# Expert weights, output weights and modulation chunks reordered in the second layer

**Profiler page.** One profiled execution on the slowest core, in us unless ns is written; L12 is line 12 of the kernel. 1 busy time (PEld: TensorE's weight loads), 2 busy tenths in 40 slices (PEclk: granted clock), 3 DMA queues, 4 the chain that ended last, 5 costly groups with the idle time before them and its releaser, 6 DMA issues. The chain is left out here.

```text
span 1574.2 us, 17267 instructions
## 1 busy us (share of the span) xinstructions
PE 1455.1 (92%) x6306; PEld 735.2 (47%) x6306; DVE 758.2 (48%) x1740; ACT 280.1 (18%) x579; POOL 120.5 (8%) x107
## 2 busy tenths in 40 slices
PE   6999999987898999889999998899889997999987
PEld 2544644443344444633333333765767874433332
DVE  4197554785778982531112123683676664211112
ACT  3201111421222210311111111210232202000000
POOL 0000010001011210010000001000001220000000
PEclk9999999999999999989999999999999998999999
DMA  9420123212335560489999986413323577999996
GB/s 374 182 94 27 54 107 107 81 54 79 109 132 194 187 238 29 161 304 406 407 410 417 409 352 237 182 67 124 131 107 134 210 271 305 424 419 421 422 421 245
DMA packets 49330, 355.57 MB, mean 226 GB/s; under 512 B 5568, under 2 KB 5952, under 8 KB 21984
## 3 DMA queue, kind: packets, MB, share of 16 engines
q1 hardware_dynamic: 41936, 330.79, 53.6%
q0 software_dynamic: 4016, 14.24, 2.5%
q10 hardware_dynamic: 3296, 9.44, 1.6%
HBM read 343.88 MB, written 10.56 MB: 225 GB/s over the span
## 5 line engine op out<-in xcount | busy, mean ns | idle before, releaser
L1161 PE MATMUL ps<-hT,ring 128*128 128x512 f32 (+1 forms) x1344 | 453.2, 492 | 4.5 <-ACT n_ L1798 3.0
L1161 PEld LDWEIGHTS ps<-hT,ring 128*128 128x128 f32 x1344 | 254.6, 192 | 178.4 <-issue 155.6
L1454 PE MATMUL ps<-ring,m 128*64 128x512 f32 x624 | 279.5, 600 | 10.4 <-ACT m L1881 3.5
L1454 PEld LDWEIGHTS ps<-ring,m 128*64 128x64 f32 x624 | 82.5, 138 | 184.7 <-issue 173.7
L2178 DVE SCALAR_TENSOR_TENSOR spare<-ring,crow 128x1024 bf16<-128x1024 f32 x120 | 157.3, 1311 | 4.2
L1174 PE MATMUL ps<-ring,hT 128*128 128x512 f32 (+1 forms) x352 | 125.1, 515 | 0.0
L1945 POOL TENSOR_TENSOR wide<-wide,gates 128x512 f32<-128x512 f32 (+1 forms) x48 | 74.2, 1547 | 407.2 <-DVE gates L2355 407.2
L1456 PE MATMUL ps<-n_,m 128*64 128x512 f32 x224 | 102.3, 606 | 0.0
L1262 PE MATMUL ps<-yT,ring 128*128 128x512 f32 (+1 forms) x256 | 94.4, 491 | 3.4 <-ACT n_ L1798 3.4
L1456 PE MATMUL ps<-wide,m 128*64 128x512 f32 x208 | 93.7, 597 | 0.0
L1174 PEld LDWEIGHTS ps<-ring,hT 128*128 128x128 f32 x352 | 66.7, 190 | 55.1 <-issue 51.4
(11 more groups left out here) (362 smaller groups left out, 1710.9 us busy)
## 6 DMA issues: line engine op xcount, KB each, us to landing
ring<-w SPq DMA_DIRECT2D x39, 2048.0 KB, 11.0
ring<-win SPq DMA_DIRECT2D x52, 1024.0 KB, 4.8
ring<-wmod SPq DMA_DIRECT2D x48, 1024.0 KB, 5.8
n_<-w SPq DMA_DIRECT2D x13, 2048.0 KB, 14.9
hT<-w SPq DMA_DIRECT2D x13, 2048.0 KB, 18.1
wide<-w SPq DMA_DIRECT2D x13, 2048.0 KB, 15.7
ring<-wbr SPq DMA_DIRECT2D x8, 1024.0 KB, 4.9
ring<-wout SPq DMA_DIRECT2D x8, 1024.0 KB, 6.4
```

The source lines that it names most:

```text
L1161: last = pe.matmul(b[:, 0:W], w[:, k, jj * P:(jj + 1) * P], hT[:, k, 0:W], start=(k == 0), stop=(k == KD - 1))
L1454: pe.matmul(ps[0:HALF, bnk, :], left[:, k, 0:HALF], even[k], start=(k == 0), stop=(k == n_k - 1), skip_group_check=True)
```

**Old kernel.**

| | before |
|---|---|
| median of 3 runs | 1580.05 us (1579.21 to 1580.08) |
| profiled execution, its time | 1575.88 us |
| its span | 1574.2 us |
| TensorE (PE) busy | 1455.1 us, 92% |
| VectorE (DVE) busy | 758.2 us, 48% |
| ScalarE (ACT) busy | 280.1 us, 18% |
| GpSimd (POOL) busy | 120.5 us, 8% |
| bytes moved | 355.57 MB, mean 226 GB/s |
| mean granted TensorE clock | 0.977 |

**Reference program.**

```python
# c -> 6 x 1024 modulation values (shift, scale, gate for both halves of the layer)
mod = silu(c) @ w_mod + b_mod
h = rms_norm(x, g1) * (1 + scale1) + shift1
z = h @ w_in                                   # all branches and 4 x 1024 gate columns
ya, yb, yc, yd = diff_attention(z), hyena(z), window_attention(z), conformer(z)
acc = sum(sigmoid(gate_i(z)) * (y_i @ w_branch[i]) for i in range(4))
x = x + gate1 * (acc @ w_out)
h = rms_norm(x, g2) * (1 + scale2) + shift2
# 16 experts, two for each token: (silu(h @ w1[e]) * (h @ w3[e])) @ w2[e]
x = x + gate2 * moe(h)
```

**Modification.** In the second layer six modulation chunks (6 to 11) move: from the second attention and the gates of branch 2 to the projections, the conformer's gates and the first attention. The output weights are loaded in two pieces of two places instead of four of one. Three sets of expert pieces (`odd` of w1, and parts of the `early` buffers) are issued at other points of the load queue.

```diff
+    turned = lambda chunks: [[g] for c in chunks for g in modv_steps(*c)]
+    if l == 0:
+        with_za, with_conformer, in_a, in_c = [], [(0, 4)], [(0, 5)], [(0, c) for c in range(6, 11)]
+        behind = [(0, 11), (1, 0), (1, 1), (1, 2), (1, 3)]
+    else:
+        with_za, with_conformer, in_a, in_c, behind = [(1, 6), (1, 7)], [(1, 8), (1, 9)], [(1, 10), (1, 11)], [], []
...
+        za_groups += [[("T", ("zAk", l, t)), ("S", ("zAkout", l, t)), ("P", ("sqA", l, t)), ("V", ("ssA", l, t))]]
+    o += merge(za_groups, turned(with_za)) + [("V", ("rsA", l))]
...
-    if l == 0:
-        with_da, in_da, in_wa, behind = [(0, 4)], [(0, 5)], [(0, 6), (0, 7), (0, 8), (0, 9), (0, 10)], \
-            [(0, 11), (1, 0), (1, 1), (1, 2), (1, 3)]
-    else:
-        with_da, in_da, in_wa, behind = [], [], [(1, 6), (1, 7)], [(1, 8), (1, 9), (1, 10), (1, 11)]
...
     if kind == "wo":
-        return [("wout", l, rest[1], half) for half in range(2)]
+        return [("wout", l, rest[1])]
...
-    return 2 if chunk[0] in ("w1", "w3", "w2") else 1
+    return 2 if chunk[0] in ("w1", "w3", "w2", "wout") else 1
...
+ORDER_AT = {s: i for i, s in enumerate(ORDER)}
+BEHIND_SCORES = next(i for i, (name, _) in enumerate(CHUNKS) if name[1] == DEPTH - 1 and any(
+    ORDER_AT[CHUNKS[b][1]] > ORDER_AT["T", ("yC", DEPTH - 1, live(DEPTH - 1) - 1)] for b in BEFORE[i]))
+LAST_WOUT = ("wout", DEPTH - 1, 1)
...
             for i, (name, _) in enumerate(CHUNKS):
+                if i == BEHIND_SCORES:
+                    sp.wait_ge(tensor_done, tensor("yC", 1, live(1) - 1))
+                    sp.dma_start(odd_at["w1"], w1[1, 1]).then_inc(odd_landed["w1"], 16)
+                    load_early(("w3", 0), ("w3", 1, 0), "attention")
...
-                    if name[0] == "w1":
+                    if name[0] == "w1" and not l:
                         sp.wait_ge(tensor_done, tensor("yC", l, live(l) - 1))
                         sp.dma_start(odd_at["w1"], w1[l, 1]).then_inc(odd_landed["w1"], 16)
-                        if l:
-                            load_early(("w3", 0), ("w3", 1, 0), "attention")
-                            sp.wait_ge(tensor_done, tensor("br", l, 2, KD - 1))
-                            sp.wait_ge(vector_done, vector(*mod_ready(l, 11)))
-                            load_early(("w1", 1), ("w1", 1, 1), "branches")
-                            load_early(("w3", 1), ("w3", 1, 1), "branches")
...
                 sp.dma_start(place, src).then_inc(here, 16)
+                if name == LAST_WOUT:
+                    sp.wait_ge(tensor_done, tensor("br", 1, 2, KD - 1))
+                    sp.wait_ge(vector_done, vector(*mod_ready(1, 11)))
+                    load_early(("w1", 1), ("w1", 1, 1), "branches")
+                    load_early(("w3", 1), ("w3", 1, 1), "branches")
```

More of the change, by code:

```diff
@@ L351, in layer_order @@
     conformer = gate_groups(3, True)
+    turned = lambda chunks: [[g] for c in chunks for g in modv_steps(*c)]
[4 more added lines that the diff above has]
+        with_za, with_conformer, in_a, in_c, behind = [(1, 6), (1, 7)], [(1, 8), (1, 9)], [(1, 10), (1, 11)], [], []
+    za_groups = []
     for t in range(TILES):
[L354 to L357, removed]
+        za_groups += [[("T", ("zAq", l, t)), ("S", ("zAqout", l, t))]] if t < tt else []
+        za_groups += [[("T", ("zAk", l, t)), ("S", ("zAkout", l, t)), ("P", ("sqA", l, t)), ("V", ("ssA", l, t))]]
+    o += merge(za_groups, turned(with_za)) + [("V", ("rsA", l))]
     projections = [[("P", ("sqC", l, t)), ("V", ("ssC", l, t))] for t in range(TILES)]
@@ L392, in attention @@
         return groups + turn
-    if l == 0:
-        with_da, in_da, in_wa, behind = [(0, 4)], [(0, 5)], [(0, 6), (0, 7), (0, 8), (0, 9), (0, 10)], \
-            [(0, 11), (1, 0), (1, 1), (1, 2), (1, 3)]
-    else:
-        with_da, in_da, in_wa, behind = [], [], [(1, 6), (1, 7)], [(1, 8), (1, 9), (1, 10), (1, 11)]
-    turned = lambda chunks: [[g] for c in chunks for g in modv_steps(*c)]
-    o += merge(conformer[:12], spread(prepared("A") + projections, turned(with_da)))
+    o += merge(conformer[:12], spread(prepared("A") + projections, turned(with_conformer)))
     units = attention("A")
@@ L404, in layer_order @@
     ropes = [[("V", ("rsC", l))]] + [g for g in prepared("C") if g[0][0] == "V"]
-    o += settled(spread(conformer[12:] + spread(gate_groups(1, False), turned(in_da)),
+    o += settled(spread(conformer[12:] + spread(gate_groups(1, False), turned(in_a)),
                         units[:half] + spread(units[half:], ropes) + turns))
-    o += settled(spread(spread(gate_groups(0, False), turned(in_wa)), attention("C")))
+    o += settled(spread(spread(gate_groups(0, False), turned(in_c)), attention("C")))
     net, spectrum = filter_groups(l + 1) if l + 1 < DEPTH else ([], [])
@@ L1057, in _ @@
                     sp.wait_ge(y_gathered[live(0) - 1], 32)
-                if name[0] in ("wmod", "wout"):
+                if name[0] == "wmod":
                     src = source[name[0]][name[1], name[2]][:, PLACE_COLS * name[3]:PLACE_COLS * (name[3] + 1)]
@@ L1341, in _ @@
                     pe.wait_ge(pool_done, pool("gadd", l, 2, KD - 1))
+                    use(("wout", l, half))
+                    w = chunk3(("wout", l, half))
                     for k in range(KD):
[L1343 to L1346, removed]
+                        last = pe.matmul(b, acc[:, k, t * P:(t + 1) * P], w[:, k, :], start=(k == 0), stop=(k == KD - 1))
                     last.then_inc(tensor_done, 1)
```

**Estimate beforehand.** The prediction took TensorE to set the pace where the change acts. Its terms, -3 + 3.2 + 2 - 1.5 = +0.7 us, led to a forecast of no change: 1580.5 us, between 1574 and 1587.

**Effect.** New time over old: 1.0036, so close to no change.

The change makes the kernel slower by about a third of a per cent. In ten runs each the changed kernel took 1584.73 us (median; the lowest 1580.26), the kernel before 1577.5 us (1575.43 to 1581.14): ratio 1.0036, 95% interval 1.0023 to 1.0049. One of the ten runs of the changed kernel, 2201.56 us at a granted clock of 0.65, was in a slow state and is left out of the ratio. The ratio is one of averages (1583.94 us against 1578.21), not of the medians, which would give 1.0046; the ratios of the experiments are of averages too and can differ from those of the medians by a tenth of a per cent. The time lies inside the forecast range of 1574 to 1587 us. The likeliest outcome named, no change within 0.2%, did not come.

A forecast was written before the change was run, and what follows sets the result against it.

The forecast's parts named there:

- The likeliest outcome named: Whole kernel: no change within 0.2%, chance 0.37, against 0.32 faster and 0.31 slower.
- The eight steps among the conformer's gates: Modulation steps following the first transposition's chain, in the conformer's gates: expected to find slack, no term in the sum.
- The first transposition: After the attention projections: two modulation steps and an addition lengthen the chain it already waits 2.43 us for, +3.2 us.
- The first attention: Second layer: eight added VectorE steps (11 us), VectorE busy 20.15 of 30 us and TensorE idle 5.7, put at +2 us.
- The head start of the weights: Experts: about 7.9 MB go earlier, but first buffer reuse stays bound to TensorE; some 3 us survive, -3 us.
- The second attention: Second layer: rid of as many modulation steps as the first attention gains, it gives back 1.5 us.
- The gates of branch 2: Gates behind the second attention: VectorE was not the limit there, so 0.
- The way to the faster side: Head start kept whole, 6.6 us of missing weights gone, first attention hides its steps: -6.6 + 3.2 - 1.5 gives 1575 us.

The follow-up runs named there:

- all steps off the two chains: Changed kernel with chunks 10 and 11 in the second attention and no step between last sum of squares and reciprocal root: 1574.59 us, ratio 0.9978.
- the steps alone: The kernel before with the six modulation chunks moved as in the change and no edit of the loads: 1584.26 us, ratio 1.0038.

**Why the prediction was right and where it was wrong.**

The main cause of the outcome, +0.36% (on average 1583.94 us against 1578.21), is VectorE time at the wrong place: of the 24 modulation steps moved, two at the end of the attention projections and eight in the first attention lie on chains that TensorE waits for. The loss has two parts: TensorE's added waits, and matmuls that ran slower at a lower granted clock behind some of its waits. In the profiled executions, in the stretch from the first gate of the conformer to the last transposition of the second attention TensorE is idle 4.3 us more, and its 481 matmuls take 6.6 us more, at a granted clock of 0.91 instead of 0.98. With the steps moved and the loads left as before, the kernel was as slow (1.0038 times the kernel before) as with the whole change (1.0036). With the eight steps of the first attention cut to 8 of 1024 columns in place it took 0.9990 times the time before. With these eight steps moved on to the second attention, and the eight steps of the projections all placed ahead of the last projection, it took 0.9978 times (median 1574.59 us). The eight steps among the conformer's gates found slack, as forecast: in that last kernel they are still there, and the waits are those of the kernel before.

That the time fell into the forecast range owes something to luck. The forecast counted from 1580.05 us, the median of three runs (the average of ten was 1578.21), and its range of 1574 to 1587 us was wide. Its sum of terms was +0.7 us (1580.75; 1580.5 was written), the measured change +5.7. The two losses were put too low and the gain of the weights too high, all three to the same side. What the sum left out is the clock: the added idle time was forecast at 5.2 us (3.2 and 2) and came out at 4.3, the slower matmuls were not priced and took 6.6 (how much of that another execution would show is uncertain by some 2.7 us: with the idle time of the kernel before unchanged, two other kernels took 2.6 and 2.8 us longer over this stretch).

**The first transposition: +3.2 us forecast, about 4.4 us measured.** The forecast was that two steps and an addition ahead of the reciprocal root come on top of a wait of 2.43 us. They do (3.4 us on VectorE), and the wait grows to 4.92 us. What was missing is the clock: behind the longer wait the next gate took 5.83 us instead of 3.62. From the first conformer gate to the one behind the second transposition the path grew from 17.13 us (1099.88 to 1117.01) to 21.57 (1098.37 to 1119.94): 2.0 us of idle time and 2.4 us of slower matmuls. With no step left ahead of the root, and nothing else undone, the ratio fell from 1.0036 to 1.0012.

**The first attention: +2 us forecast, about 6.5 us measured.** This is the mis-sized term that decided the outcome. It was a guess from the busy share of VectorE (20.15 of 30 us) and from 5.7 us of TensorE's idle time, and as a guess of idle time it was about right: 2.3 us came on top. Each engine works a fixed list in order, so a step of 1.31 us delays the softmax steps behind it, and TensorE stands at the next product of the attention: waits of 3.11, 5.08 and 1.95 us, where the kernel before has five that are 2.3 us less in sum (1.22, 2.15, 0.18, 3.37 and 0.89). The larger part, 4.1 us, is matmuls at the lower clock, among them gates of 5.81 and 5.30 us behind two of these waits; that was not in the forecast. With the eight steps moved on to the second attention alone, the ratio was 1.0002.

Sixteen matmuls took 3.62 us at a granted clock of 1.00, and 5.3 to 5.8 us in the changed kernel where they start behind a wait and recover on the way. The Trainium skill, "TensorE: Matmul & The Clock Gate", Part 1, states that the array's clock has a full and a half level and is released by activity and throttled without it. The rows agree: the first four matmuls behind a wait of 3.37 us took 2.08 us in one execution and 1.13 in another. The same part of the Trainium skill states that at the start of a kernel the number of slow matmuls varies from run to run; here the wait of 3.37 us, in the middle of a kernel, was followed by full speed in one execution and by half speed in another.

**The head start of the weights: -3 us forecast, -0.8 measured.** The mechanism was right: early pieces do not move the first reuse of a buffer, which stays bound to TensorE, so only a small part of the 19 us of transfers can count. The waits for weights fell by 2.2 us (7.0 to 4.8), but the clock fell behind one of them. In the run whose steps multiply only 8 columns it did not fall, and the experts took 226.2 us (1577.3 - 1351.1) against 227.9 before. In the other kernels with the new loads they took 227.1 to 227.7 us, and in the kernel with the steps moved and the old loads 227.6. So the term is worth at most 1.7 us, and in most profiled executions less than 1.

**The second attention: -1.5 us forecast, -1.2 measured** (49.15 us to 47.92 up to its last product). **The gates of branch 2: 0 forecast, -0.9 measured.** VectorE did not bound them, as forecast; but the wait of 1.7 us ahead of the output projection, behind GpSimd's last addition, fell to 0.7. That addition itself got shorter: it takes 1.70 us in both kernels that have modulation steps on VectorE beside it, and 0.72 us in those that have none. The stretch behind, output projection and router, gave back another 0.9 us, for which no term stood: TensorE's idle time there is the same, and its matmuls ran at a granted clock of 0.88 instead of 0.86.

**The way to the faster side** that the prediction named, all 6.6 us of missing weights gone, needed the first attention to hide its steps. It did not, and the waits for weights fell by at most 2.2 us.

**Not foreseen: the two parts depend on each other.** The prediction took the loads as a gain by themselves. With the modulation chunks left in the gates of branch 2 and only the loads changed, the kernel took 1593.02 us, 13 us more than before. The trace of that run shows two causes, which no run separates. 4 MB of expert weights went ahead of gate weights and modulation chunks, with the transfers full at 411 GB/s, and the gates of branch 2 lost some 8 us. And a load of output weights, now two places in one, had to wait for the later of two readers, there the last gate: TensorE waited 6.21 us for it, while nothing was moved for the last 5 us before it was issued.

**What to carry to other kernels.**

Cost a step that moves by the chain it is put into, not by the busy share of its engine: where an engine works a fixed list in order, look at which engine waits next behind that place, and place the step ahead of a point where its engine itself waits (here, ahead of the last projection, where VectorE sat idle 5.18 us). Add to each new wait of TensorE what the matmuls behind it take at the lower clock; here that was more than the added waits themselves. Bytes loaded early count only up to the moment when buffers come free, and they must not stand in the queue ahead of weights that are needed sooner. A load that takes two places at once starts only when the later of their two readers is done.

**What the runs showed of the hardware.**

The granted clock does not follow the length of the last wait alone. The gate behind a wait of 1.95 us took 5.30 us in the changed kernel, and 3.62 us behind a wait of 1.96 us in the run whose eight steps multiply only 8 columns. In the kernel before, a gate took 5.41 us behind a wait of 1.22 us; behind its wait of 3.37 us the matmuls ran at full speed, and at half speed in two other runs with the same order of work on TensorE around it (only the loads changed; all steps off the two chains). With the idle time unchanged this moved the stretch by 2.6 to 2.8 us (99.91 against 102.50 and 102.75), half of the difference that was measured, so a single profile of one execution can mislead by that much.

GpSimd's additions of 128x256 values at the end of the gates of branch 2 take 1.70 us where VectorE works modulation steps beside them (the kernel before, and the one with only the loads changed) and 0.72 us where it does not (the whole change, the steps alone, and the kernel with all steps off the two chains). The profile is rough on GpSimd, but the times are the same in each run.
